# Modulation units spread over the later key tiles, norm rows from broadcast columns, and the low parts of the scores' product on VectorE

## The edit

The 24 ada units that stand in `RAW` behind `kb` units 1 and 3 (16 and 8) stand behind units 1, 2 and 3 (5, 7 and 12); VectorE's places for them, ScalarE's places for the high parts of the last two `kb` units and TensorE's place for the first modulation columns follow. The low parts of all eight `z_sum` tiles are made by VectorE between its sums. The norm rows are made by float32 matmuls of a gain column, broadcast over the stationary tile, against `ident`; the diagonal tiles of GpSimd and the split gains of VectorE are gone, and the second row is made during the norm ahead of the FFN, where six filler matmuls (`keep_clock`) stood, and copied out there. Left out of the diff: declarations of buffers and semaphores.

```diff
@@ -78,7 +78,7 @@
 
 
 ADA_AFTER = {}
-for _n, _count in ((1, 16), (3, 8)):
+for _n, _count in ((1, 5), (2, 7), (3, 12)):
     ADA_AFTER[U["kb"] + _n] = _count
 for _n in range(4):
     ADA_AFTER[U["cx"] + 2 * _n + 1] = 2
@@ -518,18 +515,6 @@
                         pool.tensor_tensor(asum[:, kind, cols], asum[:, kind, cols], a_sc[:, t, h, :], ALU.add).then_inc(as_add, 1)
                         adds += 1
 
-            for d in range(1, KT):
-                pool.wait_ge(z_hi_ok, d + 1)
-                pool.tensor_tensor(z_lo[:, d, :], z_sum[:, d, :], z_hi[:, d, :].bitcast(F32), ALU.subtract).then_inc(z_lo_ok_p, 1)
-
-            pool.wait_ge(gain_ok, 6)
-            pool.wait_ge(w_done, U["xn"] + NALL)
-            pool.wait_ge(z_sh, 2 * KT)
-            for n in range(2):
-                for part, out in ((gain_hi, diag_hi[n]), (gain_lo, diag_lo[n])):
-                    pool.tensor_tensor(out[:, :, :], ident[:, :].unsqueeze(1).broadcast_to([P, KT, P]),
-                                       part[:, n, :].bitcast(F32).unsqueeze(2).broadcast_to([P, KT, P]), ALU.mult).then_inc(dg_ok, 1)
-
             def act_low(b):
                 pool.wait_ge(up_a, 2 * b + 2)
                 pool.tensor_tensor(act_lo[:, 2 * b:2 * b + 2, :], a_raw[b % 2][:, :, :],
@@ -738,8 +723,8 @@
                 transposed_out(("q", b))
             keys_out(16)
             for j in range(17, len(JOBS)):
-                if j in (21, 24):
-                    hi_through(U["kb"] + 2 + j // 24)
+                if j in (19, 22):
+                    hi_through(U["kb"] + 2 + j // 22)
                 keys_out(j)
 
             for b in range(2):
@@ -814,6 +799,7 @@
 
 
             def head_roots(blk):
+                act.wait_ge(z_lo_ok, KT)
                 for h in (2 * blk, 2 * blk + 1):
                     need(act, o_sq, h)
                     act.activation(junk2[:, 0:DV], ps[:, h, :], ACT.Square, accum_out=onum[:, 0, h:h + 1]).then_inc(o_sq, 1)
@@ -838,9 +824,8 @@
                 if i == 3:
                     heads_hi(1)
                 if i == 16 - TAIL:
-                    for n in range(2):
-                        act.wait_ge(row_mm, n + 1)
-                        act.activation(gain_row[n][:, :], pair(3 - n), ACT.Copy).then_inc(row_ok, 1)
+                    act.wait_ge(row_mm, 1)
+                    act.activation(gain_row[0][:, :], pair(3), ACT.Copy).then_inc(row_ok, 1)
 
             for n in range(2):
                 hi_through(U["wo"] + 1 + 2 * n)
@@ -887,6 +872,8 @@
                     pair_hi(0)
             for n in range(1, 4):
                 pair_hi(n)
+            act.wait_ge(row_mm, 2)
+            act.activation(gain_row[1][:, :], pair(1), ACT.Copy).then_inc(row_ok, 1)
 
 
             def ffn_conv(b):
@@ -1221,21 +1208,22 @@
             rotate(1, 1)
             lo_through(U["kb"] + 2)
             decay_scores(1)
+            raw_through(RAW_OF[U["kb"] + 2] + 3)
             key_modulation(0)
             rotate(2, 0)
             rotate(2, 1)
             lo_through(U["kb"] + 3)
-            raw_through(RAW_OF[U["kb"] + 3] + 3)
+            raw_through(RAW_OF[U["kb"] + 3] + 5)
             decay_scores(2)
             key_modulation(1)
-            raw_through(RAW_OF[U["kb"] + 3] + 7)
+            raw_through(RAW_OF[U["kb"] + 3] + 10)
             job_done(dve, JOB_OF[7, "X"])
             dve.tensor_tensor(h_own[:, :, :], hz_hi[:, :, 0:P + HALO].bitcast(F32), hz_lo[:, :, 0:P + HALO].bitcast(F32), ALU.add).then_inc(own_ok, 1)
             dve.wait_ge(own_ok, 2)
             dve.wait_ge(mask_ok, 2)
             dve.tensor_tensor(h_own[:, :, P:P + HALO], h_own[:, :, P:P + HALO],
                               mask_row[:, :].unsqueeze(1).broadcast_to([P, KT, HALO]), ALU.mult).then_inc(halo_own, 1)
-            raw_through(RAW_OF[U["kb"] + 3] + 8)
+            raw_through(RAW_OF[U["kb"] + 3] + 12)
             for b in range(2):
                 for i in range(8):
                     n = 8 * b + i
@@ -1286,11 +1274,6 @@
                     dve.scalar_tensor_tensor(scale_h[:, :], mod_b[:, 16:24], 1.0, vec[:, V_GFFN:V_GFFN + KT], ALU.add, ALU.mult).then_inc(mod_ok, 1)
                     dve.tensor_tensor(gain_y[:, :], mod_b[:, 0:8], vec[:, V_GPOST:V_GPOST + KT], ALU.mult).then_inc(gain_ok, 1)
                     dve.tensor_tensor(gain_f[:, :], mod_b[:, 24:32], vec[:, V_GFPOST:V_GFPOST + KT], ALU.mult).then_inc(gain_ok, 1)
-                    for n, g in enumerate((gain_y, gain_f)):
-                        dve.wait_ge(gain_ok, 2 + 2 * n)
-                        dve.tensor_scalar(gain_hi[:, n, :], g[:, :], 1.0, None, ALU.mult).then_inc(gain_ok, 1)
-                        dve.wait_ge(gain_ok, 3 + 2 * n)
-                        dve.tensor_tensor(gain_lo[:, n, :], g[:, :], gain_hi[:, n, :].bitcast(F32), ALU.subtract).then_inc(gain_ok, 1)
                 if i == 14:
                     scores_lo(0)
             scores_lo(1)
@@ -1310,17 +1293,21 @@
                         shifts += 1
             dve.wait_ge(z_sh, 2 * KT)
 
+            def z_low(d):
+                dve.wait_ge(z_hi_ok, d + 1)
+                dve.tensor_tensor(z_lo[:, d, :], z_sum[:, d, :], z_hi[:, d, :].bitcast(F32), ALU.subtract).then_inc(z_lo_ok, 1)
+
             for d in range(KT):
                 if d < KT - 1:
                     dve.wait_ge(z_mm, d + 1)
                 else:
                     dve.wait_ge(w_done, U["xn"] + NALL)
                 dve.scalar_tensor_tensor(z_sum[:, d, :], ps[:, d, :], scale_x[:, d, 0:1], z_sum[:, d, :], ALU.mult, ALU.add).then_inc(z_ev, 1)
-                if d == 1:
-                    dve.wait_ge(z_hi_ok, 1)
-                    dve.tensor_tensor(z_lo[:, 0, :], z_sum[:, 0, :], z_hi[:, 0, :].bitcast(F32), ALU.subtract).then_inc(z_lo_ok, 1)
-                if d == KT - 2:
-                    lo_through(U["v"] + LOOK)
+                if d >= 1:
+                    z_low(d - 1)
+                if d in (4, 6):
+                    lo_through(U["v"] + d - 2)
+            z_low(KT - 1)
 
             def heads_out(blk):
                 cols = slice(2 * blk, 2 * blk + 2)
@@ -1367,7 +1354,7 @@
                                   m_hi[:, tiles, :].rearrange("p k t -> p (k t)").bitcast(F32), ALU.subtract).then_inc(m_lo_ok, 1)
             for i in range(8 - TAIL):
                 lo_through(min(AHEAD[U["wo"] + i], U["up"] + LOOK - 2))
-            dve.wait_ge(row_ok, 2)
+            dve.wait_ge(row_ok, 1)
 
             def mean_bias(first, bias, done):
                 dve.tensor_scalar(num(bias), num(first), 1.0 / D, EPS, ALU.mult, ALU.add).then_inc(done, 1)
@@ -1610,8 +1597,9 @@
             for j in range(18, 22):
                 keys(j)
             scores(1)
+            keys(22)
             key_modulation(0)
-            for j in range(22, 26):
+            for j in range(23, 26):
                 keys(j)
             scores(2)
             key_modulation(1)
@@ -1708,10 +1696,8 @@
                         ready(s)
                     if s in NATIVE:
                         pass
-                    elif k == 0:
-                        pe.wait_ge(z_lo_ok, 1)
                     else:
-                        pe.wait_ge(z_lo_ok_p, k)
+                        pe.wait_ge(z_lo_ok, k + 1)
                     for r in range(2):
                         h = 2 * blk + r
                         if s in NATIVE:
@@ -1745,7 +1731,7 @@
 
             def merged_transposes(n):
                 pe.wait_ge(mg_ok, n + 1)
-                pe.wait_ge(row_ok, 2)
+                pe.wait_ge(row_ok, 1)
                 for j in range(4):
                     done = transpose(ps[:, 4 + n, j * P:(j + 1) * P], m_n[:, (4 * n + j) * P:(4 * n + j + 1) * P])
                 done.then_inc(mg_t, 1)
@@ -1758,13 +1744,15 @@
                 if k == 3:
                     head_transposes(1)
             pe.wait_ge(og_lo_ok, HEADS)
-            for n in range(2):
-                pe.wait_ge(dg_ok, 2 * n + 2)
-                for r in range(2):
-                    for part in (diag_hi[n], diag_lo[n]):
-                        done = pe.matmul(ps[:, 6 - 2 * n + r, :], ones_r[:, :], part[:, 4 * r:4 * r + 4, :].rearrange("p k t -> p (k t)"),
-                                         start=(part is diag_hi[n]), stop=(part is diag_lo[n]))
+            def gain_rows(gain, bank):
+
+                for k in range(KT):
+                    done = pe.matmul(ps[:, bank + k // 4, k % 4 * P:(k % 4 + 1) * P], gain[:, k:k + 1].broadcast_to([P, P]), ident[:, :],
+                                     start=True, stop=True)
                 done.then_inc(row_mm, 1)
+
+            pe.wait_ge(gain_ok, 2)
+            gain_rows(gain_y, 6)
             tail("ro", heads_split, 0)
             merged_transposes(0)
             pe.wait_ge(og_ok, HEADS)
@@ -1781,7 +1769,7 @@
 
             keep_clock(8)
             pe.wait_ge(y_dve, 5)
-            keep_clock(6)
+            gain_rows(gain_f, 2)
             for n in range(4):
```

(8 more changed lines are left out.)

## What the kernel has to compute

```python
mod = (silu(c) @ w_ada + b_ada).reshape(6, D)
h = rms_norm(x, norm_mix_pre) * (1 + mod[1]) + mod[0]      # hc: the same for ctx
q, k, v, g, ga, gb, cx, cb, cc = split(h @ w_in)
o = retention(rotary(q), rotary(k), v, states(hc))         # both directions, decay per head
y_ret = (silu(g) * o / rms(o)) @ w_ret_out
y_conv = (cb * conv(cc * cx)) @ w_conv_out
y = (sigmoid(ga) * y_conv + sigmoid(gb) * y_ret) @ w_o
x = x + mod[2] * rms_norm(y, norm_mix_post)
h = rms_norm(x, norm_ffn_pre) * (1 + mod[4]) + mod[3]
u = conv(h @ w_ffn_up); f = (silu(u[:F]) * u[F:]) @ w_ffn_down
x = x + mod[5] * rms_norm(f, norm_ffn_post)
```

## Baseline

| | |
|---|---|
| median of three runs | 577.0 us (575.39 to 577.51) |
| the profiled execution | 576.51 us, its span 574.5 us on the slowest core, 568.9 us on the fastest |
| busy: TensorE, VectorE, ScalarE, GpSimd | 527.8 (92%), 415.6 (72%), 307.8 (54%), 94.8 us (17%) |
| the chain that ended last | TensorE 53%, VectorE 24%, DMA 14%, ScalarE 4%, issue 4% |
| `L1556` scores, 160 matmuls | 19.8 us busy, idle before them 9.0 us, 8.1 of it ended by VectorE's decays `L1145` |
| `L523` GpSimd, low parts of the scores' product, 7 | 11.8 us busy, 1721 ns each |
| read from HBM | 135.89 MB, 237 GB/s over the span |

### One profiled run, no edit

How to read it: one execution, slowest core, us unless ns; L and a number is a source line. 1 busy time by engine, 2 the same in 40 slices (tenths; PEclk the granted TensorE clock), 3 DMA queues, 4 the chain that set the end, 5 groups by cost and what they waited for, 6 DMA issues and landing times.

```text
span 574.5 us, 7285 instructions; the slowest of 8 cores (568.9 to 574.5 us)
## 1 busy us (share of the span) xinstructions
PE 527.8 (92%) x2598; PEld 416.9 (73%) x2598; DVE 415.6 (72%) x553; ACT 307.8 (54%) x465; POOL 94.8 (17%) x85
## 2 busy tenths in 40 slices
PE   3989999999949999899999899999898989999985
PEld 0179888668848999898877678886587767777664
DVE  1178945586856477268979737749997888999994
ACT  4187628712011010067877854327577688877772
POOL 1000000000000008600000000009500003666630
PEclk9999999999968999899999999999999989999999
DMA  8997631394890456999999998335999959999900
GB/s 248 304 298 255 184 110 74 94 318 144 291 289 3 163 166 209 327 335 340 313 334 341 315 337 294 113 110 144 276 285 340 341 171 305 339 333 332 314 7 37
DMA packets 37843, 136.89 MB, mean 238 GB/s; under 512 B 4208, under 2 KB 4592, under 8 KB 37680
## 3 DMA queue, kind: packets, MB, share of 16 engines
q1 hardware_dynamic: 37440, 134.59, 72.5%
q0 software_dynamic: 368, 1.84, 0.9%
HBM read 135.89 MB, written 0.52 MB: 237 GB/s over the span
## 4 chain that ended last, share of the span: by engine, by line
PE 53%; DVE 24%; DMA 14%; ACT 4%; issue 4%; DVEq 0%; SPq 0%; ACTq 0%
DVE w_lo L985 13%; PE ps L1458 12%; PE ps L1460 12%; PE ps L1459 12%; PE ps L1637 6%; DMA raw<-w_ada_a 4%; DMA late<-w_gb 4%; DMA late<-w_g 3%; PE ps L1556 3%; PE ps L1478 2%; DVE ada_acc L973 2%; PE ps L1493 2%; DVE u_y L1429 2%; ACT w_hi L570 2%; DVE u_y L1431 2%
## 5 line engine op out<-in xcount | busy, mean ns | idle before, releaser
L985 DVE TENSOR_TENSOR w_lo<-late,w_hi 128x1024 fp32r<-128x1024 f32 x92 | 124.0, 1376 | 35.3 <-ACT w_hi L570 35.0
L570 ACT ACTIVATE w_hi<-late 128x1024 fp32r<-128x1024 f32 x92 | 96.1, 1057 | 61.7 <-DMA late<-w_cb 30.5
L985 DVE TENSOR_TENSOR w_lo<-raw,w_hi 128x1024 fp32r<-128x1024 f32 x55 | 73.0, 1341 | 13.2 <-ACT w_hi L570 13.0
L570 ACT ACTIVATE w_hi<-raw 128x1024 fp32r<-128x1024 f32 x55 | 57.9, 1058 | 38.4 <-DMA raw<-w_k 27.7
L973 DVE SCALAR_TENSOR_TENSOR ada_acc<-raw,silu_c,ada_acc 128x1024 f32<-128x1024 f32 x28 | 36.0, 1286 | 6.2 <-DVE ada_acc L973 5.1
L523 POOL TENSOR_TENSOR z_lo<-z_sum,z_hi 128x512 fp32r<-128x512 f32 x7 | 11.8, 1721 | 146.4 <-ACT z_hi L810 146.3
L1458 PE MATMUL ps<-w_hi,hz_hi 128*128 128x512 f32 x80 | 32.3, 404 | 3.3 <-DVE w_lo L985 3.2
L1458 PE MATMUL ps<-hx_hi,w_hi 128*128 128x256 f32 (+1 forms) x96 | 33.1, 345 | 1.2 <-DVE hx_lo L1005 1.2
L1458 PE MATMUL ps<-a_hi,w_hi 128*128 128x512 f32 x80 | 31.7, 396 | 1.0 <-ACT z_sum L807 0.9
L1458 PE MATMUL ps<-w_hi,h_hi 128*128 128x512 f32 x66 | 30.5, 463 | 1.2 <-DVE h_lo L1404 1.2
L1459 PE MATMUL ps<-a_lo,w_hi 128*128 128x512 f32 x80 | 31.6, 395 | 0.0
(11 more groups left out here) (269 smaller groups left out, 1293.3 us busy)
## 6 DMA issues: line engine op xcount, KB each, us to landing
raw<-w_ada_b SPq DMA_DIRECT2D x32, 512.0 KB, 6.2
late<-w_up SPq DMA_DIRECT2D x26, 512.0 KB, 9.2
raw<-w_up SPq DMA_DIRECT2D x18, 512.0 KB, 9.3
raw<-w_ada_a SPq DMA_DIRECT2D x16, 512.0 KB, 11.2
late<-w_dn SPq DMA_DIRECT2D x16, 512.0 KB, 10.2
tok<-tokens SPq DMA_DIRECT2D x10, 512.0 KB, 11.0
late<-w_g SPq DMA_DIRECT2D x10, 512.0 KB, 19.7
late<-w_v SPq DMA_DIRECT2D x10, 512.0 KB, 19.2
```

The costliest lines, as they stand in the source:

```text
L570: act.activation(w_hi[SLOT[s]][:, :], raw[HOME[r]][:, :], ACT.Copy).then_inc(hi_done, 1)
L985: dve.tensor_tensor(lo[:, :], src[:, :], hi[:, :].bitcast(F32), ALU.subtract).then_inc(raw_used, 1)
```

## Timing with the edit

Run time went down by 0.82%.

| | before | after |
|---|---|---|
| median of five runs | 577.51 us (575.39 to 578.84) | 572.51 us (571.26 to 573.7) |
| ratio, 95% interval | | 0.9918 (0.9891 to 0.9945) |
| profiled execution, span of its slowest core | 576.51, 574.5 us | 573.7, 571.7 us |
| median span of its eight cores | 573.6 us | 565.0 us |
| VectorE, GpSimd busy | 415.6, 94.8 us | 410.1, 71.3 us |

The kernel became 5.0 us faster (0.8%), against 8.5 to 9 us forecast. Between the two profiled executions the median core won 8.6 us and the slowest only 2.8 us. The view of the cores, of the profile after: span and mean granted clock.

What follows compares the result with a forecast made beforehand. TensorE, busy 92% of the span, was taken to bound the kernel. Key tiles 5.5, value stage 3 and norm rows 1 us sum to 9.5 us; a little held back for clock drops gave 568.5 us, range 562 to 575.5.

Steps and rivals of the forecast that it cites:

- Later key tiles: Spreading the modulation units removes TensorE's wait in the second head's scores and its low clock: 5 to 6 us won.
- 13 us of gain: Second head's scores: the wait of about 8 us goes, and the low clock behind it is worth 4 to 5 us.
- three returning waits: Before the first modulation columns about 2 us, key unit 3's low part about 5, third scores' decays about 3.
- the second of them: Four units before the low part of key unit 3: TensorE ready about 5 us too early, after two rotations.
- The stretch of transfers behind it: The gate tiles' loads start earlier by the key tiles' gain, and the transfer-bound stretch behind them shifts whole.
- Value stage: Without GpSimd's work TensorE loses less at the start of the value stage: 3 us won.
- its two reasons: Value stage: without GpSimd seven w_lo shrink by about 9 us; VectorE takes on seven low parts, 4.6 us.
- TensorE's loss in the stage: Value stage: some 29 us against about 23.5 of matmuls, so 5.5 lost, of which 2 to 3 us stay.
- What the prediction had named as a danger: Low parts precede the w_lo TensorE needs; with three new waits lowering the clock, 581 us; slower had chance 0.06.
- Norm rows: Eight matmuls become eight small ones, and the second set takes the place of filler: 1 us won.
- Both terms of this step: Norm rows: matmuls of 1.86 us become small ones of about 0.9 us; the second set replaces filler.
- The largest term: The later key tiles' gain from spreading the modulation units, 5.5 us in the sum.

## Review

### Why the time fell by 5.0 us where 8.5 to 9 were forecast

The main cause of the outcome is the spreading of the modulation units. Before, TensorE stood 8.1 us inside the second head's scores while VectorE worked off 16 units; during this wait the clock fell to half (1.2 of 2.4 GHz) for 13.7 us, 10.0 of them behind the wait. With the units spread and nothing else changed, the stretch from these scores to the first gate matmul fell from 53.0 to 47.4 us in the median core, and the quickest run took 573.55 us against 578.93 to 579.84 before on the same chip. The quickest run of the whole change took 573.94 us on that chip: the other two parts hardly show in the time.

Point by point, with what the prediction had said:

- **Later key tiles, 5 to 6 us: right, 5.6 us.** The scores lost 9.2 us (13.8 to 4.6), 8.0 of it the wait in the median core and 1.2 work at half clock. Then 2.6 us came back up to the third head's scores and 0.8 us up to the gate tiles. The forecast had counted 13 us of gain, 4 to 5 of them clock, and three returning waits of 2, 5 and 3 us. With the wait filled by idle matmuls the low clock went, and with it 3.6 us behind the scores; with the 1.2 us inside them the clock's share is 4.8 us, as said, though at 10.0 us of work in the slowest core and not at 13. The waits that came back were 1.8, 1.8 and 0.7 us in the slowest core, and the second of them was the step that was mis-sized: 1.2 to 2.5 us in all cores, not 5. Behind the first of them the clock fell to half in every core, for 3.4 to 6.8 us, so that part of what came back is slow work and not a wait: in the cores with 6.8 us the second wait was 1.2 to 1.8 us, in those with 3.4 us 2.3 to 2.5. The stretch of transfers behind it shifted whole, as said: from the gate tiles to stage `xn` it is 120.3 us before and 120.2 after. The Trainium skill, "TensorE: Matmul & The Clock Gate", under "HAM oscillation — how this bites in real kernels", describes such a return to half clock in waits between tiles; the trace agrees for the long wait, with 0.65 and 0.67 in the two windows around it before. The first short wait, of 1.8 us and with 0.76 in the window behind it, is below the 3 to 5 us of the waits in that section's example, and the clock fell behind it all the same.
- **Value stage, 3 us: right in kind, 2.0 us, and for one of its two reasons only.** Taking the diagonal tiles from GpSimd won it all: with the rows alone changed, on top of the units, the stage fell from 28.5 to 25.3 us, 3.2 us. The low parts on VectorE then took 1.2 us back (26.5). They stand ahead of the `w_lo` that TensorE needs next: its waits for `w_lo` in the stage are 3.2 us before, 0.8 with the tiles gone and GpSimd still making the low parts, and 2.1 after. The prediction had put TensorE's loss in the stage at 5.5 us, of which 2 to 3 would stay. With the tiles still there, the move even made the stage 32 to 34 us long. The prediction had joined both as GpSimd's work; only the tiles' part was on the path. What the prediction had named as a danger, these low parts in VectorE's order, was real, for 1.2 us.
- **Norm rows, 1 us: failed.** Both terms of this step were wrong. The eight matmuls with a broadcast column were put at 0.9 us in all; they took 1.70 us (16 records, from 424.01 to the next matmul at 425.71), while the eight they replaced took 1.86 us for both rows. Stage `ro` went from 27.5 to 27.4 us. The second row is not free either: its copy, 1.02 us, stands on ScalarE ahead of the FFN's weights. ScalarE, then TensorE's waits from 443 to 470 us, core 0 after:

```profile
451.33 1.02 ACT L863 ACTIVATE h_hi<-h 128x256 fp32r<-128x256 f32 x3
452.25 1.02 ACT L876 ACTIVATE gain_row<-ps 128x1024 f32<-128x1024 f32 x1
453.15 1.06 ACT L555 ACTIVATE w_hi<-raw 128x1024 fp32r<-128x1024 f32 x1
```

```profile
PE ps L1445 <- DVE h_lo L1391: 1.2, 1, 1.2
PE ps L1445 <- DVE w_lo L972: 1.2, 1, 1.2
```

  Before, the first `w_hi` followed `h_hi` directly, and the wait for `w_lo` was 0.3 us. The FFN to the end is 111.4 to 111.5 us in every core after; before, it was 110.6 to 110.8 in the five cores whose clock stayed up there. The experiments agree: with the units alone it was 110.6 us in the four cores whose clock stayed up, and with units and rows changed 111.4 in the four cores without stretches at 0.81. The rows gave 0.1 us and cost about 0.7.
- **From the parts to the time: a step the prediction did not have, and in part open.** The parts above make 5.6 - 0.3 + 2.0 + 0.1 - 0.6 = 6.8 us in the median core (with the 0.3 us by which the key stretch of the whole change, 47.7, is above that of the units alone), and a start that happened to be 1.0 us earlier brings most of the rest to 8.6 us. But the time is that of the slowest core. In the one execution of before whose cores are on record for this chip its span was 0.9 us above the median; after, it was 6.7 us above in the profiled execution and 2.5 to 6.4 us in the other four. Two things made the 6.7 us. Core 4 began the second head's scores 2.9 us later than the median core, in a part that the change does not touch. And its clock fell once more at 195 us, for 6.8 us, behind the new waits before the third decays, so that its last key tiles took 21.4 instead of 18.2 us; core 2 had the same for 3.4 us, the other six not.

  This second fall belongs to the spread units and not to the other two parts: with the units alone none of the eight cores had it in the undisturbed execution, but on each of two other chips, where the same kernel ran, one core had it for 6.8 us behind the same three waits (1.8, 2.3 and 0.7 us), and four others had it for 3.4 us. That it is new with the change is not shown, since kernels with the units as before had falls of 3.4 us at the same place in three to five of eight cores there, behind stretches at 0.81; in the undisturbed execution of before none had one. Nor is it shown that the change makes the cores less alike. On the chip where the units alone took 573.55 us the slowest core of before lay 3.4 to 4.0 us above the median in its three quickest executions, and in the quickest of the whole change 3.7 us; there the median core won 5.1 to 6.1 us and the time 5.0 to 5.9. So the 0.9 us of before may be luck of that one execution, and part of the distance from 8.6 to 5.0 us with it.

The forecast of 568.5 us was 4.0 us too low. The largest term was right; of its sum of 9.5 us 1 us too much stood in the value stage and 1.6 us in the rows, and 1.8 us more are missing between these parts and the time, where the spread of the cores stands.

### What to carry to other kernels

A program on all cores ends with its slowest core: size a change in the median core, and look at how far the slowest lies above it in several executions, as one alone can mislead (0.9 us in one execution of before, 3.4 to 4.0 in three on another chip). Where the slowest core meets short waits with a falling clock, the time pays them in full. When two engines slow each other, look which operation of the other one really lies beside the critical work, and remove that one; moving its work onto the engine that sets the pace pays it again. And a copy that is taken off one engine's idle place must be priced at its new place, in front of what waits there.

### What the runs showed of the hardware

In stage `v` VectorE and GpSimd went in step where both read two operands from SBUF: `w_lo` took 2.9 us beside diagonal tiles of 2.88 us, against 1.2 alone, and a low part 1.72 us against 0.68, while sums with one operand in PSUM stayed at 0.75. The Trainium skill, "SBUF — State Buffer", under "SBUF: two separate sides", calls the pair of ports that both engines use an exclusive lock, which an operation of VectorE with two SBUF inputs needs as well beside a GpSimd operation that reads SBUF. The trace agrees, with these 2.9 and 1.72 us and with the unchanged 0.75.

A float32 matmul of 128 columns against a broadcast column takes 213 ns (1.70 us for 8, as 16 records), so its price is that of two records and not of one.

The granted clock of identical code differed much from one chip to the next: for the kernel before, the mean of a core was 0.976 to 0.980 in the profiled execution and 0.852 to 0.939 in seven executions on the first experiment chip. The traces of the other kernels from that chip have stretches at 0.81.
